# A two-layer encoder with mixture of experts on one Trainium2 core: expert products in float32 on two 64-column halves of the array, instead of float16 parts made on the chip

## The chip, the cores and the metric

The kernel runs on one core of one Trainium2 chip, as one launch. The metric is the device time of that launch in microseconds (us). Two runs of the kernel before gave 2185.94 and 2192.26 us, median 2189.1 us.

## What is computed

Each of two layers mixes tokens (layer 0: neighbourhood attention; layer 1: a bidirectional mLSTM; both with memory cross-attention), projects, normalises, and then runs a mixture of experts over 512 tokens of width 1024. 32 experts per layer, each token goes to two. All arrays are float32. The part that the change is about:

```python
A = N * TOP_K                      # 512 tokens x 2 = 1024 rows
order = jnp.argsort(eid)
...
def expert_block(args):
    xblk, e = args
    h = jax.nn.silu(xblk @ w1[e]) * (xblk @ w3[e])     # 1024 -> 512, twice
    return h @ w2[e]                                   # 512 -> 1024
...
y = jax.ops.segment_sum(yb * row_gate[:, None].astype(yb.dtype), row_tok, num_segments=N)
```

So w1, w3 and w2 of one expert are 2 MB each, 6 MB per expert, and all 32 experts of a layer are read once.

## The kernel before

The program is written in raw engine queues: one list of instructions each for TensorE (PE), VectorE (DVE), ScalarE (ACT), GpSimd (POOL) and SyncE (SP), tied by semaphores. The order within a queue is the order in which the code is written. Loops over experts and over the blocks of an expert are hardware loops whose counts are read from `blk_i`, which the routing writes.

**Blocks.** The rows of one expert are padded to blocks of `CAP` = 64 rows; an expert has at least one block. A block is a gather of 64 rows of `x_rows` from DRAM by POOL (L1899, into `xg`), a turn of them on PE (`turn_rows`, L825), a copy to `xgT` (L1233), the two upward products (`expert` of PE, L844, into PSUM banks 1 and 2), silu and product, a turn of h (L856), its copy `hT` (L1260), the downward product (L865, banks 4 and 5), and a store of `y_blk` to `y_rows` (L936, on SP's queue). While block g is multiplied, block g + 1 is gathered and turned.

**Float16 parts.** Every float32 operand is split into a high and a low float16 part. The 64 rows of the high part and the 64 rows of the low part of x lie side by side as a stationary operand of 128 columns; the weights come as a high and a low moving operand of 512 columns. So w1 takes 8 x 2 matmuls of 512 columns, w3 the same, w2 2 x 4 x 2. The result has its two halves in PSUM partitions 0 to 63 and 64 to 127. ACT copies the upper half out (L1252, L1241) and DVE adds the lower (L1699, L1701, L1692).

**Weights.** A piece (w1, w3 or w2 of one expert, 2 MB, `load_piece`, L925 and L928) lands in one of three staging buffers `staged`. ACT writes its high part (`high_part`, L1076), DVE its low part (`low_part`, L1404, L1407, L1412), both into `parts`, which holds two experts. SP loads a staging buffer again once DVE has made the low part of the piece in it (semaphore `w_low`). In ACT's and DVE's lists the conversion of expert e + 2 follows the blocks of expert e. Pieces of experts 0 and 1 are converted early, between the steps of the output projection (`EARLY`), and the last of them after the store of `x_rows`, which borrows its place. Eight pieces are loaded before the first block is gathered, the ninth right after.

**Around it.** The output projection (`output_projection`, L609) reads w_out in four chunks that SP loads into `AREA` and ACT and DVE split. Then come the first norm (`norm1`), the turn of x (`transposed_x`, L570 with filler products L555), the router's product (L797), the routing on DVE, with two Exp on ACT (L1224, L1226), the scatter of row numbers by POOL (L1881), and the expert stage. After it POOL gathers the results (L1912) once the last `y_rows` store has landed, and `combine_and_norm2` ends the layer. Layer 1's mLSTM has float32 products (L745 and L751 with part of their operands on 64 rows, L765 on 128).

Of the kernel before, what the change touches and what calls it, by code (L numbers as in the profile page):

```python
# [43 lines left out]
P = 128  # L44
# [42 lines left out]
H_SCALE = 8.0  # L87
# [3 lines left out]
DVE_COLS = 1024  # L91
ACT_RUNS = [[(DVE_COLS, 2048), (2048, 4096)], [(0, 2048), (2048, 4096)], [(0, 2048), (2048, 4096)]]
N_RUNS = sum(len(runs) for runs in ACT_RUNS)
# [80 lines left out]
def encoder(nc, x, mem, w_mem_kv, na_w_in, na_rpb, ml_w_in, ml_conv_w, ml_conv_b, ml_gate_b, ml_norm_g, w_out,  # L174
# [3 lines left out]
    with ctx:  # L178
# [17 lines left out]
        x_rows = dram("x_rows", [T, 2 * D], F16)  # L196
# [16 lines left out]
        blk_i = sb("blk_i", [1, 2 * NE + 1], I32)  # L213
        slot_tab = sb("slot_tab", [CAP, MAX_BLOCKS + 2], I32)
        const16 = sb("const16", [P, 3, P], F16)
        ident16, earlier16, ones16 = (const16[:, i, :] for i in range(3))
# [13 lines left out]
        def ring(off, *dims):  # L230
# [5 lines left out]
            elif len(dims) == 3:  # L236
# [58 lines left out]
                 for v in (probT0, probT1)]  # L295
# [4 lines left out]
        staged = [RING[:, 24576 + 4096 * i:24576 + 4096 * (i + 1)] for i in range(3)]  # L300
        parts = [[RING[:, 4096 * (3 * q + i):4096 * (3 * q + i + 1)].bitcast(F16).rearrange("p (a n) -> p a n", a=2)
                  for i in range(3)] for q in range(2)]

        y_got = ring(24576, 2 * TT, D)
        ln2_p = ring(24576 + 8192, 2, D)
# [3 lines left out]
        xg = AREA[0:CAP, 0:1024].bitcast(F16)  # L309
        xgT = AREA[:, 1024:1536].bitcast(F16).rearrange("p (k s) -> p k s", s=P)  # L310
        hs = AREA[0:CAP, 1536:2048]
        h3 = AREA[0:CAP, 2048:2560]
        h_parts = AREA[0:CAP, 2560:3072].bitcast(F16).rearrange("p (a f) -> p a f", a=2)
        hT = AREA[:, 3072:3328].bitcast(F16).rearrange("p (k s) -> p k s", s=P)
        y_blk = AREA[0:CAP, 3328:4352]
# [11 lines left out]
        def chunk_staged(l, n):  # L327
            width = chunks[l][n][3] if n < n_proj[l] else 256
            return chunk_buf[n % 2][:, 0:KT * width].rearrange("p (k f) -> p k f", f=width)

# [49 lines left out]
        h1_full, h3_full, h1_summed, h3_summed = sems("h1_full"), sems("h3_full"), sems("h1_summed"), sems("h3_summed")  # L380
        silu_ready, h_ready_e, h_high, h_low = sems("silu_ready"), sems("h_ready_e"), sems("h_high"), sems("h_low")
        hT_full, hT_ready = sems("hT_full"), sems("hT_ready")
        h1_upper, h3_upper, y_upper = sems("h1_upper"), sems("h3_upper"), sems("y_upper")
        w_high, w_low, x_high, x_low = sems("w_high"), sems("w_low"), sem("x_high"), sem("x_low")
        const16_set, w_first = sem("const16_set"), sem("w_first")
        y_full, y_ready, y_stored = sems("y_full"), sems("y_ready"), sems("y_stored")
        w_in = [sems(f"w_in_l{l}_", 3) for l in range(DEPTH)]
# [23 lines left out]

        EARLY = [(0, 0), (0, 1), (0, 2), (1, 0), (1, 1)]
# [77 lines left out]
        def x_parts(t):  # L490

            return parts[1][2].rearrange("p a (b n) -> p (a b n)", b=2)[:, 2 * D * t:2 * D * (t + 1)]\
                .rearrange("p (a k f) -> p a k f", a=2, k=KT)

        def by_tile(row):

            return row.rearrange("p (f k) -> p k f", k=KT)

# [44 lines left out]
        def _(pe):  # L543
# [276 lines left out]
            def turn_rows(l, g):  # L820

                bank = PS[:, 0, :].bitcast(F16)
                for k in range(KT):
                    for a in range(2):
                        mm = nc.tensor.transpose(bank[:, k * P + a * CAP:k * P + (a + 1) * CAP],  # L825
                                                 xg[:, a * D + k * P:a * D + (k + 1) * P], ident16[0:CAP, 0:CAP])
                mm.then_inc(xgT_full[l], 1)

            def expert(l, e, q):


                n, g0 = blocks_of(pe, e)
                split = pe.to_reg(3 * e + 3)
# [37 lines left out]
            for l in range(DEPTH):  # L871
# [21 lines left out]
                with pe.Fori(0, NE, 2) as e:  # L893
                    for q in range(2):
                        expert(l, e + q, q)
# [1049 lines left out]
```

## Time and profile before

| what | value |
|---|---|
| median of the two runs | 2189.1 us |
| the two runs | 2185.94 and 2192.26 us |
| span of the profiled execution, first to last instruction | 2166.3 us |
| median less that span | 22.8 us |
| mean granted TensorE clock, share of 2.4 GHz | 0.838 |
| blocks: layer 0 / layer 1 | 32 / 36 |
| expert stage of layer 0: first product to first result gather | 371.8 to 985.9 us |
| expert stage of layer 1: first product to first result gather | 1446.2 to 2129.5 us |

The profile gives the span of the execution that it took; its own time beside it is not listed, so the sums in the prediction are made on the span and carried to the median by the 22.8 us that lie around it (19.6 to 26.0 by the two runs). Times in rows are us from the start of the span. A row of a timeline is a start, a duration, the engine, the line of the code, the operation, what it writes and reads, the size, and a count; in brackets, how long the engine had been idle and what ended that. SPq is SyncE's sequencer, which issues transfers; PEld is the weight load of TensorE. In rows of windows the numbers after the window are its length, busy time of the engines asked for with the count of instructions, the granted TensorE clock as a share of 2.4 GHz, the busy share of the 16 DMA engines, and GB/s.

### The profile page before, as it was taken

To read this page: it belongs to the slowest core of one execution; us is meant where nothing else is said; L and a number is where in the kernel's file an instruction comes from. 1 tells how busy PE (TensorE), PEld (TensorE's weight loads), DVE (VectorE), ACT (ScalarE), POOL (GpSimd) and SP (SyncE) were. 2 spreads that over 40 slices of the span, in tenths; PEclk is the share of its full clock that TensorE was granted. 3 is DMA by queue.
4 is the path that set the end of the run, shared out by engine and by line. 5 is a ranking of instruction groups with operands and counts; after the bars stand their busy time and mean duration, and the time that the engine had idled before them with its cause. 6 is when DMAs were issued, how large, how long until landed. Compare 5 with 4: busy or idle time off the path is not lost.

```text
span 2166.3 us, 27575 instructions
## 1 busy us (share of the span) xinstructions
PE 1572.9 (73%) x8892; PEld 830.5 (38%) x8893; DVE 1599.4 (74%) x1700; ACT 1264.6 (58%) x1402; POOL 226.2 (10%) x242
## 2 busy tenths in 40 slices
PE   6969893777777676774998798827777676777771
PEld 5626671333333333332476346613333333333330
DVE  2327894899999999966933447937999998797945
ACT  2215552778888888863433213426888887786842
POOL 1400012000000001003001000120000000000003
PEclk8989996888888888886998579958888888888885
DMA  9340182799999999954331003527899999797923
GB/s 288 109 136 5 42 329 88 276 358 361 362 358 357 361 355 360 361 185 129 118 101 40 1 0 138 236 93 262 331 357 361 358 359 357 253 361 259 356 104 126
DMA packets 122516, 508.62 MB, mean 235 GB/s; under 512 B 21828, under 2 KB 55136, under 8 KB 106080
## 3 DMA queue, kind: packets, MB, share of 16 engines
q1 hardware_dynamic: 111552, 472.71, 60.5%
q0 software_dynamic: 10912, 35.20, 5.2%
q8 instruction: 34, 0.56, 0.1%
q14 instruction: 18, 0.15, 0.0%
HBM read 477.45 MB, written 30.45 MB: 234 GB/s over the span
## 4 chain that ended last, share of the span: by engine, by line
DVE 33%; PE 23%; issue 18%; ACT 10%; DMA 9%; DVEq 3%; SPq 1%; POOL 1%; ACTq 1%; POOLq 0%
DVE RING L1412 13%; PE PS L609 10%; ACT RING L1076 6%; DMA RING<-in_moe_w 5%; PE PS L844 3%; DVE AREA L1692 2%; PE PS L751 2%; PE PS L865 2%; DMA AREA<-in_na_w_in 2%; DVE AREA L1704 2%; DVE AREA L1708 2%; DVE AREA L1699 2%; ACT AREA L1254 2%; PE PS L856 2%; DVEq L482 1%
## 5 line engine op out<-in xcount | busy, mean ns | idle before, releaser
L1412 DVE SCALAR_TENSOR_TENSOR RING<-RING 128x2048 f16<-128x2048 f32 (+1 forms) x384 | 789.1, 2110 | 59.8 <-ACT RING L1076 59.7
L1076 ACT ACTIVATE RING<-RING 128x2048 f16<-128x2048 f32 (+1 forms) x384 | 649.6, 1758 | 55.4 <-DMA RING<-in_moe_w 49.7
L844 PE MATMUL PS<-RING,AREA 128*128 128x512 f16 x2176 | 485.1, 382 | 2.7 <-ACT AREA L1233 2.7
L865 PE MATMUL PS<-RING,AREA 128*128 128x512 f16 x1088 | 383.8, 530 | 49.9 <-issue 49.9
L844 PEld LDWEIGHTS PS<-RING,AREA 128*128 128x128 f16 x2176 | 213.4, 98 | 263.1 <-issue 9.0
L856 PE MATMUL PS<-const,AREA 64*128 64x64 f16 x544 | 35.7, 220 | 302.5 <-DVE AREA L1708 302.5
L865 PEld LDWEIGHTS PS<-RING,AREA 128*128 128x128 f16 x1088 | 133.4, 127 | 276.8 <-issue 244.3
L609 PE MATMUL PS<-RING,XT 128*128 128x256 f16 (+1 forms) x1728 | 188.0, 272 | 12.9 <-DVE RING L1323 9.8
L609 PEld LDWEIGHTS PS<-RING,XT 128*128 128x128 f16 x1728 | 164.4, 99 | 36.9 <-DVE RING L1323 12.4
L609 PE MATMUL PS<-XT,RING 128*128 128x512 f16 x672 | 147.8, 383 | 23.4 <-DVE RING L1323 20.7
L1895 POOL COPY idx_now<-slot_tab 64x1 int32 (+1 forms) x70 | 38.2, 546 | 1094.6 <-PE PS L825 1086.1
L1323 DVE SCALAR_TENSOR_TENSOR RING<-AREA,RING 128x2048 f16<-128x2048 f32 (+1 forms) x31 | 75.2, 2424 | 96.3 <-ACT RING L1045 94.5
L856 PEld LDWEIGHTS PS<-const,AREA 64*128 64x128 f16 x544 | 27.5, 112 | 308.8 <-issue 308.8
L1699 DVE TENSOR_TENSOR AREA<-PS,AREA 64x512 f32<-64x512 f32 x68 | 46.1, 677 | 129.9 <-ACT AREA L1252 129.7
L1252 ACT ACTIVATE AREA<-PS 64x512 f32<-64x512 f32 x136 | 76.8, 587 | 60.2 <-PE PS L844 60.1
L1260 ACT ACTIVATE AREA<-PS 128x512 f16<-128x512 f16 x68 | 40.6, 597 | 114.2 <-PE PS L856 114.2
L609 PEld LDWEIGHTS PS<-XT,RING 128*128 128x128 f16 x672 | 65.9, 98 | 104.2 <-DVE RING L1323 24.1
L1233 ACT ACTIVATE AREA<-PS 128x1024 f16<-128x1024 f16 x70 | 71.6, 1023 | 54.2 <-PE PS L825 52.6
L1045 ACT ACTIVATE RING<-AREA 128x2048 f16<-128x2048 f32 (+1 forms) x31 | 59.2, 1910 | 73.0 <-DMA AREA<-in_na_w_in 46.8
L1241 ACT ACTIVATE AREA<-PS 64x1024 f32<-64x1024 f32 x70 | 71.4, 1021 | 49.9 <-DMA y_rows<-AREA 27.9
L1692 DVE TENSOR_TENSOR AREA<-PS,AREA 64x1024 f32<-64x1024 f32 x70 | 84.6, 1208 | 16.0 <-ACT AREA L1241 16.0
L825 PE MATMUL PS<-const,AREA 64*128 64x64 f16 x1120 | 45.4, 192 | 59.3 <-DMA AREA<-x_rows,idx_now 59.3
(222 smaller groups left out, 1726.2 us busy)
## 6 DMA issues: line engine op xcount, KB each, us to landing
RING<-in_moe_w SPq DMA_DIRECT2D x192, 2048.0 KB, 9.4
y_rows<-AREA SPq DMA_DIRECT2D x70, 256.0 KB, 9.0
AREA<-in_ml_w_in SPq DMA_DIRECT2D x12, 1024.0 KB, 5.3
AREA<-in_na_w_in SPq DMA_DIRECT2D x10, 1024.0 KB, 13.1
AREA<-in_w_out SPq DMA_DIRECT2D x8, 1024.0 KB, 8.0
y_rows<-RING POOLq DMA_DIRECT2D x8, 512.0 KB, 13.7
x_rows<-RING POOLq DMA_DIRECT2D x2, 2048.0 KB, 7.4
RING<-v_rows SPq DMA_DIRECT2D x8, 384.0 KB
```

The costliest lines, as they stand in the source:

```text
L609: mm = nc.tensor.matmul(out, x[:, a, k, :], w[:, b, k, :], start=(k == 0 and n == 0), stop=(k == KT - 1 and n == 2))
L844: mm = nc.tensor.matmul(PS[:, bank, :], xgT[:, k, :], parts[q][piece][:, a, k * FE:(k + 1) * FE], start=(k == 0 and a == 0), stop=(k == KT ...
L856: mm = nc.tensor.transpose(bank[:, k * P + a * CAP:k * P + (a + 1) * CAP], h_parts[:, a, k * P:(k + 1) * P], ident16[0:CAP, 0:CAP])
L865: mm = nc.tensor.matmul(PS[:, 4 + c, :], hT[:, k, :], parts[q][2][:, a, k * D + c * FE:k * D + (c + 1) * FE], start=(k == 0 and a == 0), s ...
L1076: nc.scalar.activation(parts[q][piece][:, 0, lo:hi], staged[piece][:, lo:hi], ACT.Copy, scale=W_SCALE).then_inc(w_high[l], 1)
L1233: nc.scalar.activation(xgT.rearrange("p k s -> p (k s)"), PS[:, 0, :].bitcast(F16), ACT.Copy)\
L1241: nc.scalar.activation(y_blk.rearrange("p (a b) -> p a b", b=512), PS[CAP:P, 4:6, :], ACT.Copy)\
L1252: nc.scalar.activation(dst, PS[CAP:P, bank, :], ACT.Copy).then_inc(upper[l], 1)
L1323: nc.vector.scalar_tensor_tensor(out=chunk_parts(l, n)[:, 1], in0=chunk_staged(l, n), scalar=W_SCALE, in1=chunk_parts(l, n)[:, 0], op0=ALU ...
L1412: ins = nc.vector.scalar_tensor_tensor(out=low[:, lo:hi], in0=staged[piece][:, lo:hi], scalar=W_SCALE, in1=high[:, lo:hi], op0=ALU.mult, o ...
L1692: nc.vector.tensor_tensor(y_v, PS[0:CAP, 4:6, :], y_v, ALU.add).then_inc(y_ready[l], 1)
L1699: nc.vector.tensor_tensor(hs, PS[0:CAP, 1, :], hs, ALU.add).then_inc(h1_summed[l], 1)
```

## The change

The experts' weights are used as they are, in float32. RING is cut into nine pieces of 16 KB per partition, `piece_slot`; three whole experts fit. SP reloads a slot as soon as TensorE has done the last product of that piece for the last block of its expert (`reload`, semaphores `h1_full`, `h3_full`, `y_full`). All conversions of expert weights, of x and of h are gone, and so are the copies and adds that joined the two parts.

x stands alone as a stationary operand of 64 columns. Each product is done as two matmuls: one half of the weight columns goes to PSUM partitions 0 to 63, the other half to partitions 64 to 127 of the same bank. So w1 and w3 take 8 x 2 matmuls of 256 columns each, w2 takes 4 x 2 of 512 columns. `h_blk` and `y_blk` lie on 128 partitions.

ACT does silu out of PSUM, copies `xgT` and `y_blk`, and issues the store of `y_blk` from its own queue; SP stores nothing of the experts any more. Two w_out chunks and the parameters of the first norm are loaded from ACT's queue as well. The copy of x for the gather (`XP`, in XT's place) is made by ACT after the router's product and before its two Exp. Nine pieces are loaded ahead of the first block.

```diff
+PIECE = 4096
+SLOTS = 9
+HF = FE // 2
...
+        def piece_slot(e3, piece):
+
+            j = (3 * e3 + piece + 6) % SLOTS
+            return j, RING[:, PIECE * j:PIECE * (j + 1)]
...
-                        for k in range(KT):
-                            for a in range(2):
-                                mm = nc.tensor.matmul(PS[:, bank, :], xgT[:, k, :],
-                                                      parts[q][piece][:, a, k * FE:(k + 1) * FE],
-                                                      start=(k == 0 and a == 0), stop=(k == KT - 1 and a == 1))
+                        slot, w = slots[piece]
+                        settle(pe)
+                        pe.wait_ge(w_in[slot], landed)
+                        for k in range(KT):
+                            for half in range(2):
+                                mm = nc.tensor.matmul(PS[CAP * half:CAP * half + CAP, bank, 0:HF], xgT[:, k, :],
+                                                      w[:, k * FE + HF * half:k * FE + HF * half + HF],
+                                                      start=(k == 0), stop=(k == KT - 1))
                         mm.then_inc(full[l], 1)
...
-                    pe.wait_ge(h_low[l], now)
...
+                    pe.wait_ge(h_ready_e[l], now)
+                    for c in range(2):
+                        mm = nc.tensor.transpose(PS[:, 3, c * P:(c + 1) * P], h_blk[:, c * P:(c + 1) * P], ident)
...
+                    for k in range(FT):
+                        for half in range(2):
+                            mm = nc.tensor.matmul(PS[CAP * half:CAP * half + CAP, 4, :],
+                                                  hT[:, (k % 2) * P + (k // 2) * CAP:(k % 2) * P + (k // 2) * CAP + CAP],
+                                                  w[:, k * D + FE * half:k * D + FE * half + FE],
+                                                  start=(k == 0), stop=(k == FT - 1))
                     mm.then_inc(y_full[l], 1)
...
+            def reload(l, e, e3):
+
+                last = last_block(e)
+                for piece, used in enumerate((h1_full, h3_full, y_full)):
+                    settle(sp)
+                    sp.wait_ge(used[l], last)
+                    load_piece(l, e + 3, e3, piece)
...
-                with sp.Fori(0, NE - 3) as e:
-                    store_blocks(l, e)
-                    for piece in range(3):
-                        load_piece(l, e + 3, piece)
...
+                with sp.Fori(0, NE - 5, 3) as e:
+                    for e3 in range(3):
+                        reload(l, e + e3, e3)
...
+                for k in range(0, KT, 2):
+                    drain(l, ("x1T", k), XT[:, k, :])
+                wait_full(act, l, ("logitsT", 0))
                 for t in range(TT):
...
+                    nc.scalar.activation(XP[:, t, :].rearrange("p (k f) -> p k f", k=KT), by_tile(X[:, t, :]), ACT.Copy)\
+                        .then_inc(xp_set, 1)
                 rv = routing_views(l)
                 act.wait_ge(gdiff, l + 1)
...
+                with act.Fori(1, end) as g:
+                    nc.scalar.activation(warm, ones[0:1, 0:1], ACT.Silu)
+                    act.wait_ge(h1_full[l], g)
+                    nc.scalar.activation(silu_h, PS[:, 1, 0:HF], ACT.Silu).then_inc(silu_ready[l], 1)
+                    rows_out(g + 1)
                     act.wait_ge(y_full[l], g)
...
+                    act.wait_ge(y_stored[l], g * 16)
+                    nc.scalar.activation(y_blk, PS[:, 4, :], ACT.Copy).then_inc(y_ready[l], 1)
+                    act.wait_ge(y_ready[l], g + 1)
+                    act.dma_start(y_rows[bass.ds(g * CAP, CAP), :].rearrange("s (h n) -> h s n", h=2), y_blk)\
+                        .then_inc(y_stored[l], 16)
...
-                low_part(l, 1, 2, 1)
-                dve.sem_inc(y_full[l], 1)
-                with dve.Fori(0, NE - 2, 2) as e:
-                    for q in range(2):
-                        expert(l, e + q)
-                        for piece in range(3):
-                            low_part(l, e + q + 2, piece, q)
...
                 end = blocks_end(dve)
-                outputs_out(l, end)
+                with dve.Fori(1, end) as g:
+                    dve.wait_ge(h3_full[l], g)
+                    dve.wait_ge(silu_ready[l], g)
+                    nc.vector.tensor_tensor(h_blk, PS[:, 2, 0:HF], silu_h, ALU.mult).then_inc(h_ready_e[l], 1)
+                    dve.wait_ge(hT_full[l], g)
+                    nc.vector.tensor_copy(hT, PS[:, 3, 0:HF]).then_inc(hT_ready[l], 1)
```

TensorE's list, one block of an expert, in the kernel before (sizes are output partitions x columns):

```order
L844 MATMUL PS<-RING,AREA 128x512 x32
L825 MATMUL PS<-const,AREA 128x64 x16
L856 MATMUL PS<-const,AREA 128x64 x8
L865 MATMUL PS<-RING,AREA 128x512 x16
L836 REGISTER_ALU
```

The same place in the changed kernel; L849 is the upward products, L828 the turn of the next rows, L859 the turn of h, L869 the downward product:

```order
L849 MATMUL PS<-RING,AREA 64x256 x32
L828 MATMUL PS<-CF,AREA 128x64 x8
L859 MATMUL PS<-CF,AREA 128x128 x2
L869 MATMUL PS<-RING,AREA 64x512 x8
L838 REGISTER_ALU
```

The sequence of steps is the same; 48 float16 matmuls of 512 columns on 128 output partitions became 32 of 256 and 8 of 512 float32 columns on 64.

ACT's list from the router to the first turn of rows, before (L1220 is the high part of x, L1224 and L1226 the two Exp, L1076 the last early weight conversion, L1233 the first copy of `xgT`):

```order
L1220 ACTIVATE RING<-X 128x1024 x3
L1035 ACTIVATE XT<-PS 128x512 x4
L1220 ACTIVATE RING<-X 128x1024
L1224 ACT_TABLE_LOAD
L1224 ACTIVATE AREA<-AREA 128x16
L1226 ACTIVATE AREA<-AREA 128x4
L1076 ACTIVATE RING<-RING 128x2048 x2
L1233 ACTIVATE AREA<-PS 128x1024
```

And now (L1214 is the copy of x for the gather, L1218 and L1220 the two Exp, L1224 the scaling of x by ALPHA, L1229 the first copy of `xgT`):

```order
L1029 ACTIVATE XT<-PS 128x512 x4
L1214 ACTIVATE XT<-X 128x1024 x4
L1218 ACT_TABLE_LOAD
L1218 ACTIVATE AREA<-AREA 128x16
L1220 ACTIVATE AREA<-AREA 128x4
L1224 ACTIVATE X<-X 128x1024 x4
```

Four copies of x now stand between the copies of the turned x and the first Exp, where one stood.

## Rows read from the trace of the kernel before

**Rows 1.** The page: busy time, share of the span and instructions of each engine.
```profile
PE 1572.9 (73%) x8892; PEld 830.5 (38%) x8893; DVE 1599.4 (74%) x1700; ACT 1264.6 (58%) x1402; POOL 226.2 (10%) x242
```

**Rows 2.** Windows, all engines: PE, PEld, DVE, ACT, POOL busy, clock, DMA, GB/s.
```profile
268.00:312.00 44.00, 44.00 (x376) 37.55 (x375) 39.92 (x47) 22.05 (x14) 0.00 (x0) 1.00 1.02 411
500.00:900.00 400.00, 286.72 (x1521) 126.42 (x1518) 374.64 (x275) 328.84 (x306) 32.75 (x42) 0.84 0.99 360
...
1446.20:2125.00 678.80, 492.06 (x2592) 216.38 (x2592) 556.18 (x421) 501.63 (x486) 53.96 (x71) 0.84 0.83 301
```

**Rows 3.** Timeline of SyncE's sequencer: one expert's loads, then the stage's end.
```profile
600.85 4.58 SPq L925 DMA_DIRECT2D RING<-in_moe_w  x2
...
612.93 0.51 SPq L936 DMA_DIRECT2D y_rows<-AREA  x1
619.86 4.58 SPq L925 DMA_DIRECT2D RING<-in_moe_w  x2
...
932.22 0.39 SPq L928 DMA_DIRECT2D RING<-in_moe_w  x1
...
982.28 0.47 SPq L1017 DMA_DIRECT2D y_rows<-AREA  x1
```

**Rows 4.** Timeline of VectorE, one expert.
```profile
803.14 0.68 DVE L1404 TENSOR_SCALAR RING<-RING 128x1024 f16<-128x1024 f32 x1
...
807.35 11.10 DVE L1412 SCALAR_TENSOR_TENSOR RING<-RING 128x2048 f16<-128x2048 f32 x5 [0.57 <-ACT RING L1076]
...
822.14 0.68 DVE L1404 TENSOR_SCALAR RING<-RING 128x1024 f16<-128x1024 f32 x1
```

**Rows 5.** Windows of 1 us (no engine): clock, DMA share, GB/s.
```profile
615.00:616.00 1.00, 0.50 0.97 217
616.00:617.00 1.00, 0.50 1.01 262
617.00:618.00 1.00, 0.50 1.07 283
```

**Rows 6.** Timeline of TensorE: turns of x and the router's float32 product, layer 1.
```profile
1397.22 1.04 PE L570 MATMUL PS<-CF,X 128*128 128x128 f32 x8
1398.35 7.03 PE L797 MATMUL PS<-XT,wr 128*36 128x512 f32 x16
```

**Rows 7.** Timeline of TensorE: an expert block; the first products of both layers.
```profile
804.67 5.09 PE L865 MATMUL PS<-RING,AREA 128*128 128x512 f16 x16 [0.73 <-issue]
...
371.80 9.92 PE L844 MATMUL PS<-RING,AREA 128*128 128x512 f16 x32 [1.47 <-ACT AREA L1233]
...
1446.21 8.62 PE L844 MATMUL PS<-RING,AREA 128*128 128x512 f16 x32 [1.26 <-ACT AREA L1233]
```

**Rows 8.** Timeline of TensorE: float32 products on 64 rows each, mLSTM.
```profile
1234.11 1.06 PE L745 MATMUL PS<-RING,CF 64*128 64x512 f32 x1
1234.12 1.22 PE L751 MATMUL PS<-RING 64*128 64x512 f32 x1
```

**Rows 9.** Windows, PE busy, clock: stretches of the mLSTM, then one block's float16 products.
```profile
1216.00:1252.00 36.00, 36.00 (x41) 0.50 0.00 0
...
1321.80:1328.80 7.00, 7.00 (x17) 1.00 0.00 0
804.60:809.60 5.00, 4.93 (x17) 0.69 1.03 342
```

**Rows 10.** Timeline of ScalarE, VectorE, GpSimd: router; first gather of results per layer.
```profile
327.90 2.09 ACT L1220 ACTIVATE RING<-X 128x1024 f16<-128x1024 f32 x1
330.00 1.28 ACT L1224 ACT_TABLE_LOAD   x1
...
1412.08 0.16 DVE L1658 TENSOR_REDUCE AREA<-AREA 128x4 f32<-128x16 f32 x1
...
985.90 0.95 POOL L1912 DMA_INDIRECT RING<-y_rows,dest  x1 [32.98 <-DMA y_rows<-AREA]
...
2129.51 0.97 POOL L1912 DMA_INDIRECT RING<-y_rows,dest  x1 [33.86 <-DMA y_rows<-AREA]
```

More of the change, by code:

```diff
@@ L861, in expert @@
                     pe.wait_ge(y_ready[l], now)
-                    for c in range(2):
-                        for k in range(FT):
-                            for a in range(2):
-                                mm = nc.tensor.matmul(PS[:, 4 + c, :], hT[:, k, :],
-                                                      parts[q][2][:, a, k * D + c * FE:k * D + (c + 1) * FE],
-                                                      start=(k == 0 and a == 0), stop=(k == FT - 1 and a == 1))
+                    slot, w = slots[2]
+                    settle(pe)
+                    pe.wait_ge(w_in[slot], landed)
+                    for k in range(FT):
[4 more added lines that the diff above has]
+                                                  start=(k == 0), stop=(k == FT - 1))
                     mm.then_inc(y_full[l], 1)
@@ L1015, in _ @@
+                for e in range(NE - 5, NE - 3):
+                    reload(l, e, e % 3)
+                last = last_block(NE - 3)
+                settle(sp)
+                sp.wait_ge(h1_full[l], last)
+                sp.dma_start(ln2_p[:, 0, :], ln2_g[l:l + 1, :].partition_broadcast(P)).then_inc(ln2_in, 16)
+                sp.dma_start(ln2_p[:, 1, :], ln2_b[l:l + 1, :].partition_broadcast(P)).then_inc(ln2_in, 16)
                 end = blocks_end(sp)
-                sp.wait_ge(y_ready[l], end)
@@ L1017, in _ @@
[L1017 removed]
                 if l + 1 < DEPTH:
[L1019 removed]
+                    sp.wait_ge(y_stored[l], end * 16)
                     for n in range(2):
@@ L1264, in _ @@
-                act.wait_ge(blocks_ready, l + 1)
-                rows_out(1)
-                with act.Fori(0, NE - 2, 2) as e:
-                    for q in range(2):
-                        after = expert(e + q)
-                        for piece in range(3):
-                            if piece == 2:
-                                act.wait_ge(y_full[l], act.to_reg(after))
-                            high_part(l, e + q + 2, piece, q)
-                expert(NE - 2)
-                expert(NE - 1)
@@ L1905, in _ @@
                     gather(g, False)
-                stored = pool.to_reg(16 * (end + 1))
+                stored = pool.to_reg(16 * end)
                 settle(pool)
```

276 lines of the change are left out of this document (81 added, 195 removed).

## The prediction, on record before the changed kernel ran

> **What bounds the kernel now.** I read the page's busy shares first: DVE 74%, PE 73%, ACT 58% [rows 1]. No engine is full, so the stages have to be read apart. The windows show that the two expert stages, 614 and 683 us long (371.8 to 985.9 and 1446.2 to 2129.5), hold 60% of the span. In the steady part of layer 0 DVE is busy 94%, the DMA engines 99%, PE 72% [rows 2]. Next the timeline of loads: an expert's first piece is issued at 600.85, the next expert's at 619.86, a period of 19.0 us [rows 3]. VectorE's timeline gives the same 19.0: from 803.14 to 822.14 it makes the low parts and does the sums of one block, with idle moments of 0.57 us or less [rows 4]. An expert moves three pieces of 2048 KB, a store and a gather of 256 KB, 6.82 MB in all; over 19.0 us that is 359 GB/s, the 360 of the window. So two limits stand side by side, and the question is whether the transfers would go faster if the conversions let them. The best witness is 268 to 312: weight pieces queue there without waiting, and 411 GB/s move for 44 us with DVE and ACT as busy as they were [rows 2]. I read this as: the steady 360 is set by three staging buffers that are handed back in step with DVE. In layer 1 the DMA share over the stage is only 0.83 [rows 2], because each of the four experts with a second block stops conversions and so loads. Last, the stages' ends: in layer 0 the last piece is issued at 932.2, the last store at 982.3 [rows 3], since a landed piece still has two conversions and two experts' blocks ahead of it.
>
> **The transfers, part by part.** With nine slots SP has up to six pieces to load while PE works on one expert, and a slot is free when PE has read it, not when DVE has. The period of a load-bound stage is between 6.82 MB / 411 GB/s = 16.6 us and the 19.0 of today. Just behind a y store (612.9, with the next gather) three windows of 1 us show 217, 262 and 283 GB/s [rows 3, 5], which loses 1.15 us against 411. That part stays, since the same bytes are stored and gathered. I take 17.6, near the lower end because the window of 411 is the row most like the new state.
>
> The Trainium skill (DMA: Bandwidth & Descriptors, "Where 436 GB/s comes from") says that for transfers between HBM and SBUF the HBM side binds at about 358 GB/s per core. By that rule the period would stay 19.0; the stage's 360 agrees with it and the 411 of rows 2 does not.
>
> **TensorE.** The router's float32 product is the nearest row: eight products of 512 columns take 7.03 us at clock 1.00, in 16 records, so 0.88 us for 512 columns [rows 6]; a stationary operand of 36 columns does not make it cheaper. A new block has 32 x 256 + 8 x 512 = 12,288 columns, 24 times 512: 21.1 us one after another. Added are eight turns of x at 1.04 us [rows 6], two of h at 0.3 (the same rows' rate, and a bit) and the wait for the copy hT, 0.73 [rows 7]: 2.1 us. The block therefore takes 21.1 / f + 2.1, where f says how much the two column halves overlap: 12.6 us for f = 2, 23.2 for f = 1. No row of before has two column halves, so f is bounded from both sides by 1 and 2. The nearest rows are float32 products on two halves of the array's rows: L745 and L751 start 0.01 us apart and run together [rows 8]. I take f near 2. It must only exceed 21.1 / (17.6 - 2.1) = 1.36 for the loads to be the bound. Layer 1 has 36 blocks for 32 experts, but the slots ahead keep loads going through a second block.
>
> The Trainium skill (TensorE: Matmul & The Clock Gate, Part 3) gives 2.38 times for three column tiles side by side. No row here has such tiles; a like share for two halves would be an estimate of 1.6, still over 1.36.
>
> **What goes.** On DVE the low parts and sums, on ACT the high parts and copies: 94% and 82% of 19.0 us [rows 2], so 17.8 and 15.6 us per expert. What is left per block is two DVE instructions of 256 columns and three of ACT of at most 512, and they hide under the loads. The last piece needs only its product.
>
> **The start of a stage.** The four copies of x on ACT come before the Exp. In layer 1 the router's product ends at 1405.4 [rows 6]; four copies of 2.09 and a table load of 1.28 [rows 10] and two Exp end near 1415.4, and DVE needs them at 1412.1 [rows 10]: +3.4 us on the way to the gather. The copy xgT of 512 columns is 0.4 shorter. So +3.0 per layer. The x_rows store stays hidden behind the scatter of row numbers. The output projection is bound by PE (44 of 44 us busy, 268 to 312 [rows 2]); taking five early conversions off DVE gives nothing there, and I cost that, ACT's w_out loads and the norm's parameters at nothing; if a w_out chunk came late behind the weight pieces it would cost up to 6 us a layer.
>
> **The sum.** From a stage's first product to its first result gather: first product 6.5 us until its slot is given back (64% of the 9.92 at a clock that begins low [rows 7]; the new w1 product is about as long for f = 2), 29 experts x 17.6 = 510.4, 2 for the way of a transfer (an estimate), 3.9 for the last downward product, 4.4 for its copy and store: 527.2. Layer 0: it starts at 371.8 + 3.0 = 374.8 and gathers at 902.0 instead of 985.9 [rows 10], 83.9 earlier. Layer 1: it starts at 1446.2 [rows 7] - 83.9 + 3.0 = 1365.3; four more blocks bring 4 x 2.2 = 8.8 us of stores and gathers; it gathers at 1901.3 instead of 2129.5 [rows 10]. That is 228.2 us. The span becomes 2166.3 - 228.2 = 1938, and with the 22.8 that lie between span and median 1961 us. In general, time = 940 + 58 x period.
>
> **The rivals.**
> 1. *The transfers stay at 19.0 us.* For it: stage after stage reads 360 at a DMA share of 0.99. Against: 411 at 1.02 [rows 2]. Time 940 + 58 x 19.0 = 2042. Still faster, since the ends of the stages and the second blocks no longer wait.
> 2. *The column halves run one after another* (slower than before). Place: the products L849 and L869. Price: 23.2 us per block, 68 blocks. The stage is then PE's: the span is 884 + 68 x block, 2461, time 2484. It decides from 18.9 us per block on (f under 1.26): there the new time passes the old. For it: both halves feed from the same partitions, unlike rows 8. Against: nothing but rows 8.
> 3. *TensorE runs at its lower clock.* From 1216 to 1252 PE is busy 36 of 36 us with float32 products, half of them on 64 rows, at clock 0.50; the full-height float32 filler at 1321.8 has 1.00; the downward product of a block, which follows the wait for h, gets 0.69 [rows 9]. The new products use all 128 rows, and waits between pieces should be about 2 us, so I expect mostly 1.00. If it stayed at 0.50 with f = 2, the block would take 21.1 + 2.7 = 23.8 and the time be 2525; a mixture, or f near 1.4, ends between 1980 and 2250. Half clock and f = 1 together would give 44.9 a block and 3960.
>
> **How the numbers follow.** Load-bound near 17.6: 0.56 (1875 to 2010). Rival 1: 0.17 (2010 to 2075). A mixed clock or a partial overlap that makes PE the bound but still gains over 2%: 0.05, up to 2145; about the same time: 0.05. Rivals 2 and 3 in full: 0.13. Both together: 0.04. The predicted time is 1961. The range from 1875 to 2140 leaves out the 0.17 of slow cases, and a little at each end. A measurement of this kernel tells about 2% from no change, 2145 to 2233: faster 0.78, same 0.05, slower 0.17.
>
> **What would show it.** Right: the issue of an expert's first piece repeats every 17 to 18 us with GB/s near 390 over the steady part; the product records of the two halves overlap, and a w1 takes about 3.6 us at clock 1.00; the last store follows the last landing by less than 10 us; second blocks leave no gap in the DMA row; PE is the engine that waits. Wrong: a period of 19 with DMA share at 0.99 (rival 1); records of the halves end to end and PE over 95% busy (rival 2); a granted clock of 0.5 in the stage (rival 3); a wait for the first Exp longer than 4 us. The step on which most hangs is f: if it is under 1.26 the sign turns.

## The result and the profile after

The changed kernel takes 2333.9 us (2327.2 to 2340.6, two runs) against 2189.1: the ratio is 1.0665, with a 95% interval of 1.0583 to 1.0747. It is slower by 6.7%, where the prediction was 1961 us and faster. Two traces used further down, of the split store and of the moved w_out chunk, come from executions of 1958.2 and 1956.7 us, slower than the medians of those kernels. The page of the profile after, in its busy shares, its chain of waits (by engine, then by line) and its DMA issues (the last column is us from issue to landing):

```profile
span 2325.0 us, 26129 instructions
PE 1505.8 (65%) x10100; PEld 939.0 (40%) x10101; DVE 495.9 (21%) x972; ACT 439.3 (19%) x780; POOL 192.8 (8%) x243
...
DMA 57%; PE 23%; DVE 10%; ACT 4%; issue 3%; SPq 1%; POOL 1%; ACTq 1%; POOLq 0%; DVEq 0%
...
L849 PE MATMUL PS<-RING,AREA 128*64 128x256 f32 x4352 | 487.3, 382 | 2.5 <-ACT AREA L1229 2.5
...
L859 PE MATMUL PS<-CF,AREA 128*128 128x128 f32 x136 | 35.7, 354 | 523.7 <-DVE AREA L1726 523.5
...
L1726 DVE TENSOR_TENSOR AREA<-PS,AREA 128x256 f32<-128x256 f32 x68 | 28.9, 425 | 1371.6 <-ACT AREA L1238 965.3
L1242 ACT ACTIVATE AREA<-PS 128x512 f32<-128x512 f32 x68 | 40.6, 597 | 1050.7 <-DMA y_rows<-AREA 932.4
...
RING<-in_moe_w SPq DMA_DIRECT2D x192, 2048.0 KB, 15.9
y_rows<-AREA ACTq DMA_DIRECT2D x68, 256.0 KB
```

Everything the change takes away is gone: DVE is down from 74% to 21%, ACT from 58% to 19% [rows 1]. Yet no engine has become full; PE is less busy than before. The chain is 57% DMA, and the group L1242, the copy of y to its buffer, sat idle 932 us until the store of the block before had landed. The reader should stop at this row. It isn't an engine's load, it is a wait for 256 KB. What stands behind it in line: VectorE's L1726 waits 965 us for ScalarE's silu, which is queued behind the y copy, and PE waits 523.5 us for L1726, at the turn of h (L859). Among PE's waits in this trace there is none for a weight piece.

The chain of waits in order of time (start, us, what) names the stores that hold it up. Six of them, between 586 and 755 us:

```profile
586.63 29.14 DMA y_rows<-AREA
616.56 13.79 DMA y_rows<-AREA
631.13 33.47 DMA y_rows<-AREA
675.98 29.04 DMA y_rows<-AREA
705.81 13.99 DMA y_rows<-AREA
720.58 33.94 DMA y_rows<-AREA
```

A store needs 14 to 34 us to land there, where the weights stream beside it; the store of the kernel before landed beside them in 9.5 us at most. At the end of the second stage they don't stream (59 GB/s in 2240 to 2280): the last store is issued at 2279.1, the gathers that need it go at 2287.7, and none of the blocks there waits at L1242. So even alone it takes about 8.5 us, where the last store of layer 0 took 3.6 before (982.3 to 985.9 [rows 3, 10]).

How many DMA engines carry it can be read where nothing else moves. Windows of 1 us (their length, granted clock, DMA share, GB/s); the first two lie behind the store of 616.56, the third in the last store:

```profile
619.00:620.00 1.00, 0.50 1.19 508
620.00:621.00 1.00, 0.50 0.13 51
...
2283.00:2284.00 1.00, 0.50 0.13 47
```

A share of 0.13 of 16 engines is 2 engines. From 620 to 628 the share stays at 0.10 to 0.14 with 37 to 55 GB/s: two engines still work off what they have, and 14 have nothing to do. That the two are the same engines that carry the store is what the last store, which moves alone at 0.13, makes likely.

The windows of the kernel after (us, busy of each engine with its count, granted clock, DMA share, GB/s):

```profile
500.00:900.00 400.00, 226.56 (x1596) 134.26 (x1593) 15.29 (x36) 50.42 (x87) 19.83 (x36) 0.77 0.79 305
1500.00:1850.00 350.00, 200.09 (x1404) 119.18 (x1406) 19.89 (x77) 54.59 (x85) 28.83 (x44) 0.76 0.72 272
```

Where layer 0 moved 360 GB/s at a DMA share of 0.99 [rows 2], it now moves 305 at 0.79 (the first 38 us of the second window lie ahead of layer 1's experts, so that its 272 is too low for the stage; 1600 to 2200 reads 294). The transfers are slower, and by the share of 16 engines they have room. The stage of layer 0 lasts from 385.5 to 1088.0, 702.6 us (614.1 before), that of layer 1 from 1538.4 to 2287.7, 749.3 us (683.3 before).

What PE does when it is left alone is seen on its timeline (start, us, line; in brackets the idle time ahead and its cause):

```profile
399.73 7.11 PE L849 MATMUL PS<-RING,AREA 128*64 128x256 f32 x64
406.77 0.72 PE L828 MATMUL PS<-CF,AREA 64*128 64x64 f32 x8
407.45 0.41 PE L859 MATMUL PS<-CF,AREA 128*128 128x128 f32 x2
408.42 3.65 PE L869 MATMUL PS<-RING,AREA 128*64 128x512 f32 x16 [0.56 <-issue]
411.88 7.11 PE L849 MATMUL PS<-RING,AREA 128*64 128x256 f32 x64
418.92 0.71 PE L828 MATMUL PS<-CF,AREA 64*128 64x64 f32 x8
434.86 0.66 PE L859 MATMUL PS<-CF,AREA 128*128 128x128 f32 x2 [15.24 <-DVE AREA L1726]
436.09 6.06 PE L869 MATMUL PS<-RING,AREA 128*64 128x512 f32 x16 [0.56 <-issue]
```

The block from 399.73 to 411.88 takes 12.15 us; the next one stands 15.24 us before the turn of h, and its downward product then runs 6.06 instead of 3.65 us, at a granted clock of 0.59 (436 to 442) where 412 to 419, ahead of the pause, had 1.00. That is how a late store reaches the loads: store, y copy, silu, h, PE, slots given back late, fewer loads.

### The profile page after: what moved, and what is told of

It reads as the page before. It is cut to its first block, busy times and chain, and to the rows that moved or that the text cites. A ratio compares the mean times of both kernels' runs of the same rounds, so it can differ in the third digit from the quotient of the medians.

```text
span 2325.0 us, 26129 instructions
## 1 busy us (share of the span) xinstructions
PE 1505.8 (65%) x10100; PEld 939.0 (40%) x10101; DVE 495.9 (21%) x972; ACT 439.3 (19%) x780; POOL 192.8 (8%) x243
## 4 chain that ended last, share of the span: by engine, by line
DMA 57%; PE 23%; DVE 10%; ACT 4%; issue 3%; SPq 1%; POOL 1%; ACTq 1%; POOLq 0%; DVEq 0%
DMA y_rows<-AREA 51%; PE PS L614 10%; PE PS L869 4%; DMA AREA<-in_w_out 3%; PE PS L849 2%; DMA AREA<-in_na_w_in 2%; PE PS L756 2%; ACT AREA L1242 2%; DVE RING L1290 1%; DVE X L1395 1%; SPq L977 1%; DVE X L1369 1%; ACT XT L1214 1%; POOL slot_token L1790 1%; DVE X L1367 1%
## 5 line engine op out<-in xcount | busy, mean ns | idle before, releaser
L849 PE MATMUL PS<-RING,AREA 128*64 128x256 f32 x4352 | 487.3, 382 | 2.5 <-ACT AREA L1229 2.5
L849 PEld LDWEIGHTS PS<-RING,AREA 128*64 128x64 f32 x4352 | 359.8, 138 | 145.3 <-issue 41.5
L859 PE MATMUL PS<-CF,AREA 128*128 128x128 f32 x136 | 35.7, 354 | 523.7 <-DVE AREA L1726 523.5
L869 PE MATMUL PS<-RING,AREA 128*64 128x512 f32 x1088 | 317.3, 735 | 38.3 <-issue 34.9
L1726 DVE TENSOR_TENSOR AREA<-PS,AREA 128x256 f32<-128x256 f32 x68 | 28.9, 425 | 1371.6 <-ACT AREA L1238 965.3
L1242 ACT ACTIVATE AREA<-PS 128x512 f32<-128x512 f32 x68 | 40.6, 597 | 1050.7 <-DMA y_rows<-AREA 932.4
L859 PEld LDWEIGHTS PS<-CF,AREA 128*128 128x128 f32 x136 | 16.4, 169 | 530.1 <-issue 527.8
L869 PEld LDWEIGHTS PS<-RING,AREA 128*64 128x64 f32 x1088 | 101.9, 169 | 214.8 <-issue 214.8
L828 PE MATMUL PS<-CF,AREA 64*128 64x64 f32 x560 | 50.4, 231 | 59.9 <-DMA AREA<-x_rows,idx_now 59.9
L828 PEld LDWEIGHTS PS<-CF,AREA 64*128 64x128 f32 x560 | 40.8, 141 | 86.2 <-issue 86.2
L1229 ACT ACTIVATE AREA<-PS 128x512 f32<-128x512 f32 x70 | 40.9, 584 | 152.3 <-PE PS L828 152.3
L1808 POOL DMA_INDIRECT AREA<-x_rows,idx_now x70 | 64.8, 925 | 54.6 <-POOL idx_now L1804 51.6
L560 PE MATMUL PS<-CF 128*128 128x512 f32 (+3 forms) x128 | 51.3, 545 | 0.0
```

What stands on the lines that cost most here:

```text
L560: nc.tensor.matmul(out, ident, CF[:, 0:out.shape[-1]], start=True, stop=True)
L828: mm = nc.tensor.transpose(PS[:, 0, k * CAP:(k + 1) * CAP], xg[:, k * P:(k + 1) * P], ident[0:CAP, 0:CAP])
L849: mm = nc.tensor.matmul(PS[CAP * half:CAP * half + CAP, bank, 0:HF], xgT[:, k, :], w[:, k * FE + HF * half:k * FE + HF * half + HF], start ...
L859: mm = nc.tensor.transpose(PS[:, 3, c * P:(c + 1) * P], h_blk[:, c * P:(c + 1) * P], ident)
L869: mm = nc.tensor.matmul(PS[CAP * half:CAP * half + CAP, 4, :], hT[:, (k % 2) * P + (k // 2) * CAP:(k % 2) * P + (k // 2) * CAP + CAP], w[: ...
L1242: nc.scalar.activation(y_blk, PS[:, 4, :], ACT.Copy).then_inc(y_ready[l], 1)
```

## The experiments

The theories. **A**: the one store of y goes through an access pattern whose outermost dimension is the two column halves (`"s (h n) -> h s n"`), and so only 2 of the core's 16 DMA engines carry it, 128 KB each. **B**: it is slow because ScalarE's queue is served behind SyncE's, which is always full of weight loads. **C**: any store takes long to land, and what is new is that one y_blk makes everything wait for it. The first four kernels tell these apart.

The Trainium skill (DMA: Bandwidth & Descriptors, "Why a DMA increments its semaphore by 16 and not by 1") states the rule behind A: the number of engines is the largest up to 16 that divides the slowest dimension, other than 1, of both access patterns, and on a hardware queue the lowest-numbered engines are taken. By that rule this store has 2 engines and the store of the kernel before, 64 rows outermost, 16. The share of 0.13 above agrees with it for the changed kernel, and so do the rows below.

### Two stores, each with 64 rows outermost

```diff
-act.dma_start(y_rows[bass.ds(g * CAP, CAP), :].rearrange("s (h n) -> h s n", h=2), y_blk)\
-    .then_inc(y_stored[l], 16)
+for h in range(2):
+    act.dma_start(y_rows[bass.ds(g * CAP, CAP), FE * h:FE * h + FE],
+                  y_blk[CAP * h:CAP * h + CAP, :]).then_inc(y_stored[l], 16)
```

(and 32 for 16 where y_stored is counted)

> The changed kernel, its store of y issued as two stores of 64 partitions each (one per half of the columns), so that the outermost dimension of each is 64 rows and not 2 halves; everything else as it is. Theory A (the one store is spread over 2 of the 16 DMA engines, lands 20 to 30 us after its issue, and holds the only y_blk): the wait of the y copy for the store, 932 us in all, falls under 150 us, the period of a block falls to 17.6 to 19.0 us, the time to 1970 to 2070 us. Theory B (the store is slow since ScalarE's queue is served behind SyncE's deeply filled one, whatever its pattern): no change, 2300 to 2345 us, and the wait stays above 800 us. Theory C (any store needs some 9 us or more to land, and with one y_blk that alone holds the block): 2120 to 2250 us.

Measured: 1932.5 us (1917.9 to 1958.2), ratio to before 0.8809 (0.8770 to 0.8848). B and C are out. The window 500 to 900, the issues, and the timeline of ScalarE:

```profile
500.00:900.00 400.00, 307.01 (x2088) 186.57 (x2090) 19.55 (x46) 68.45 (x115) 25.34 (x46) 0.92 1.02 395
```

```profile
RING<-in_moe_w SPq DMA_DIRECT2D x192, 2048.0 KB, 36.9
y_rows<-AREA ACTq DMA_DIRECT2D x136, 128.0 KB, 7.0
```

```profile
614.34 0.60 ACT L1242 ACTIVATE AREA<-PS 128x512 f32<-128x512 f32 x1 [4.08 <-PE PS L869]
615.10 1.13 ACTq L1245 DMA_DIRECT2D y_rows<-AREA  x2
...
631.51 0.60 ACT L1242 ACTIVATE AREA<-PS 128x512 f32<-128x512 f32 x1 [4.08 <-PE PS L869]
```

Same queue, same bytes, same single y_blk: the store lands in 7.0 us, the y copy now waits for PE, and for the store only 8.2 us in all, and 395 GB/s move at a share of 1.02. The last store, alone, has its gather 3.7 us after its issue. Now PE waits for weight pieces (153.6 us, 62 times): the loads are the bound. The block repeats after 17.17 us. The time is below A's 1970 to 2070, and the period below its 17.6 to 19.0.

### Two buffers, with the store as it was

```diff
-y_blk = AREA[:, 2304:2816]
+y_blks = [AREA[:, 2304:2816], AREA[:, 2816:3328]]
...
-with act.Fori(1, end) as g:
+with act.Fori(1, end, 2) as g0:
+    for d in range(2):
+        g, y_blk, stored = g0 + d, y_blks[d], y_stored2[d][l]
```

> The changed kernel with its store as it is (the pattern with 2 halves outermost) but two y_blk buffers, used in turn, each with its own semaphore; so a store has a block more to land. Theory A: the stall of the y copy goes mostly, but two DMA engines still carry 128 KB a block each more than the others (528 KB against 400 KB), which at the 25.7 GB/s per engine of the stretch with 411 GB/s is 20.5 us a block: by 940 + 58 x period 2100 to 2160 us. Theory B: the store gets one block more, but is starved as before: 2180 to 2330 us. Theory C (one buffer is all that is wrong): 1970 to 2050 us.

Measured: 2221.4 us (2207.1 to 2237.1), ratio to before 1.0189 (1.0141 to 1.0238). A second buffer gives back 113 us, by comparison across two sets of runs, and leaves 289 that only the pattern gives back. C is out again. But A missed too, in both of its numbers: the time is over 2160, and the y copy still waited 908.1 us where most of the 932.4 was to go. The chain shows why:

```profile
797.29 46.73 DMA y_rows<-AREA
844.86 41.42 DMA y_rows<-AREA
887.13 40.66 DMA y_rows<-AREA
```

```profile
500.00:900.00 400.00, 240.25 (x1670) 139.55 (x1672) 16.14 (x38) 42.55 (x85) 19.75 (x36) 0.81 0.82 313
```

With twice the time to land in, a store takes over 40 us. This is a backlog and not a latency. The window says the same: at 313 GB/s a block of 6.816 MB takes 21.8 us. If two engines carry the store, each of them moves 393.2 KB of weights, 16.4 of the gather and 131.1 of the store, 540.7 KB in 21.8 us: 24.8 GB/s. In the kernel with split stores all 16 move 426.0 KB in 17.3 us: 24.7 GB/s. The busiest engine carries the same in both. A's 20.5 us came from 528 KB at 25.7 GB/s; with 540.7 at 24.8 its formula gives 940 + 58 x 21.8 = 2204.

### Both

The two edits above together.

> Both edits: two stores of 64 partitions each and two y_blk buffers. Theory A: nothing is left of the y copy's wait, and the weights alone set the period: as with the split alone or up to 30 us below it, 1960 to 2050 us. Theory B: as with two buffers alone, above 2180 us. Theory C: as with two buffers alone, 1970 to 2050 us, but well below the split alone.

Measured: 1925.2 us (1919.4 to 1948.4), ratio 0.8845 (0.8781 to 0.8909), below A's 1960 to 2050. The second buffer adds nothing that can be measured once the store is spread; the window 500 to 900 reads as with the split alone:

```profile
500.00:900.00 400.00, 311.70 (x2076) 188.71 (x2076) 19.55 (x46) 55.33 (x104) 24.90 (x45) 0.91 0.99 388
```

Both versions beat both given kernels, and the split alone is the simpler one.

### The pattern alone, in the kernel before

```diff
-sp.dma_start(y_rows[bass.ds((g - 1) * CAP, CAP), :], y_blk).then_inc(y_stored[l], 16)
+sp.dma_start(y_rows[bass.ds((g - 1) * CAP, CAP), :].rearrange("(s h) n -> h s n", h=2), y_blk)\
+    .then_inc(y_stored[l], 16)
```

> The kernel before with one edit: its store of y (on SyncE's queue) takes even and odd rows of the block as an outermost dimension of 2, so that the rows of y lie in another order in memory (and layer 1 starts from other values); its bytes and its queue stay. Theory A: this pattern alone makes the store slow: two DMA engines carry 128 KB a block more, and the y copy waits: 2240 to 2400 us. Theory B (the queue, not the pattern, is at fault): 2180 to 2210 us. Theory C (landing time of any store): no change, 2180 to 2210 us.

Measured: 2351.9 us in one run, beside 2186.2 for the kernel before. The old kernel, with its own queue, its own buffers and its own arithmetic, loses 166 us by an outermost 2. Layer 0's stage, which the other order of rows does not reach, lasts 700.3 us instead of 614.1. Its window:

```profile
500.00:900.00 400.00, 251.12 (x1324) 110.81 (x1321) 331.60 (x240) 290.76 (x270) 58.94 (x38) 0.79 0.88 314
```

314 GB/s, as in the two-buffer kernel at 313: 540.7 KB in 21.7 us, 24.9 GB/s. Two kernels with little in common in their expert stage have the same limit, and it is the one that A gives. It shows at different waits. Here the store's landing holds the y copy only 114.9 us (27.9 before), and ScalarE waits 195.5 us for weight pieces (49.7 before), since the store lies in the same queue as they; in the two-buffer kernel PE waits for no piece, and the y copy waits 908 us for the store.

### Four instead of two

Two kernels and a third with one buffer more, to see whether it is the number of engines, the bytes or the number of packets that counts. Four quarters of the columns outermost:

```diff
-.rearrange("s (h n) -> h s n", h=2)
+.rearrange("s (h n) -> h s n", h=4)
```

> The changed kernel with one edit: the one store of y has 4 quarters of columns outermost instead of 2 halves (the values of y lie in another order in memory, in pieces of 1 KB). If the count of the outermost dimension is the count of DMA engines that carry the store (theory A), four engines carry 64 KB a block more each, 464 KB against 400 KB: the store lands in about half of the changed kernel's time, 9 to 16 us, the period is 18 to 20 us, the time 1990 to 2110 us. If any outermost dimension other than the partitions makes a store slow in another way: 2250 us or more.

Every fourth half-row outermost:

```diff
-.rearrange("s (h n) -> h s n", h=2)
+.rearrange("s (h n) -> (s h) n", h=2).rearrange("(s a) n -> a s n", a=4)
```

> The changed kernel, its one store of y again over an outermost dimension of 4, now of every fourth half-row of the block (values in another order in memory): 4 engines with 32 packets of 2 KB each, where four quarters of columns gave 4 engines 64 packets of 1 KB each and the changed kernel gives 2 engines 64 packets of 2 KB. One y_blk. If a store lands when its longest list of packets has been served in turn with the weight packets (theory F, the count of packets per engine): it lands in half the time, mostly under 16 us, and the two-engine and four-quarter kernels' waits of the y copy (932 and 767 us) fall under 300; the period is then set by what four engines carry, 475 KB at some 24.5 GB/s each = 19.4 us, time 2050 to 2110 us. If the bytes or the number of engines set the landing (theory G): as with four quarters, 2200 to 2230 us.

Four quarters and two buffers:

> Four quarters of columns outermost and two y_blk buffers. With two halves and two buffers the time was 2221 us, 22.1 us a block, which is 541 KB per engine at 24.5 GB/s. If the bytes of the busiest engines set the period once the buffer does not: 475 KB at 24.5 GB/s = 19.4 us, time 2050 to 2100 us. If each of the 64 packets of an engine costs the same whether it is 1 or 2 KB: as with two halves, 2190 to 2230 us.

Measured, one run each: 2217.0, 2115.5 and 2097.0 us. In the same order, the window 500 to 900 of the four quarters, of the half-rows and of the two buffers:

```profile
500.00:900.00 400.00, 239.58 (x1705) 142.89 (x1705) 16.14 (x38) 57.76 (x99) 20.86 (x38) 0.78 0.86 328
```

```profile
500.00:900.00 400.00, 291.89 (x1906) 159.78 (x1904) 17.83 (x42) 59.26 (x105) 23.04 (x42) 0.84 0.95 363
```

```profile
500.00:900.00 400.00, 275.52 (x1894) 159.22 (x1896) 18.69 (x44) 48.98 (x99) 22.88 (x43) 0.83 0.93 359
```

If four engines carry the store, the busiest move 475.1 KB a block. That gives 22.9, 25.3 and 25.0 GB/s each. So the half-rows and the two buffers fall on the same limit as all kernels above, and the third came out where the bytes had put it (2050 to 2100). The first of the three did not: its 2217.0 lies between the 1990 to 2110 of A and the 2250 of its rival, and its limit is elsewhere. Of the 400 windows of 1 us from 500 to 900, 13 are empty there, so its engines are not busy all the time; the changed kernel, the lowest of the others with 24.2 GB/s, has 13 such windows too. The half-rows and the four quarters with two buffers have none, and their lowest shares, 0.18 and 0.16, are above the 0.13 of two engines. Its stores, and those of the half-rows, in the chain:

```profile
605.88 27.45 DMA y_rows<-AREA
634.11 12.00 DMA y_rows<-AREA
646.90 29.28 DMA y_rows<-AREA
```

```profile
620.50 17.93 DMA y_rows<-AREA
639.22 17.98 DMA y_rows<-AREA
657.98 17.88 DMA y_rows<-AREA
```

The same bytes over the same number of engines, in half as many packets of twice the size, land in 18 us every time instead of 12 to 29, and cost 101 us less. That speaks for packets being served in turn. But the half-rows' y copy still waited 844 us in all, where the theory of packet counts wanted under 300, the landing was over its 16 us, and the time just over its 2110. The rival, 2200 to 2230, is missed by far more. So the bytes of the busiest engines explain the throughput, and how exactly the packets of two queues share an engine, which decides the landing time of one store, stays open.

### Is f really 2?

The split-store kernel with both column halves on the same 64 columns:

```diff
-PS[CAP * half:CAP * half + CAP, bank, 0:HF]
+PS[0:CAP, bank + 4 * half, 0:HF]
...
-PS[CAP * half:CAP * half + CAP, 4, :]
+PS[0:CAP, 4 + 3 * half, :]
```

> The split-store kernel with the two column halves of each product of an expert written to the same 64 columns of the array and partitions 0 to 63 of two PSUM banks, so that they cannot run side by side; the same count and sizes of products (the second halves of h and y are then not what they should be). If the side-by-side halves are what makes a block 12 us (f = 2 against f = 1): the records of a pair follow each other, a block takes 21.1 + 2.1 = 23.2 us, TensorE is over 90% busy in the stages, and by 884 + 68 x block + 23 the time is 2440 to 2500 us. If the array would take two such products at this rate anyway: no change from the split store, 1925 to 1965 us.

Measured: 2561.2 us in one run. PE's timeline (a float32 product leaves two records, so 64 records are the 32 products of w1 and w3, and 16 the 8 of w2):

```profile
602.28 13.98 PE L849 MATMUL PS<-RING,AREA 128*64 128x256 f32 x64
616.19 0.71 PE L828 MATMUL PS<-CF,AREA 64*128 64x64 f32 x8
616.87 0.41 PE L859 MATMUL PS<-CF,AREA 128*128 128x128 f32 x2
617.84 7.05 PE L869 MATMUL PS<-RING,AREA 128*64 128x512 f32 x16 [0.56 <-DVE AREA L1729]
624.73 13.98 PE L849 MATMUL PS<-RING,AREA 128*64 128x256 f32 x64
```

The products of w1 and w3 take 13.98 us against 7.11, those of w2 7.05 against 3.65: 1.97 and 1.93 times. The overlap is real and all but complete, and the block of 22.45 us is near the 23.2 of f = 1. The time lies above the expected 2440 to 2500 since other values of h give layer 1 another routing: 75 blocks in all instead of 68, which by 884 + 75 x 22.45 + 23 would be 2591, and 2570 with the 2 us that lie between span and time (see below).

### What held the kernel before at 19.0 us

```diff
 for lo, hi in ACT_RUNS[piece]:
+    hi = hi if isinstance(e, int) else (lo + hi) // 2
```

(on ScalarE and on VectorE alike, and half of VectorE's own 1024 columns)

> The kernel before, but from the third expert of each layer on VectorE and ScalarE convert only the first half of each of their runs (the other half of the parts keeps an earlier expert's weights, so that the experts' results are not theirs); loads, products and stores stay. Theory D (the conversions, not the transfers, set the 19.0 us and the 360 GB/s): the period falls to between 16.6 and 18.0 us, GB/s to 380 or more, the time to 2060 to 2130 us. Theory E (transfers go at about 360 GB/s here whatever the conversions do): the period stays within 18.5 to 19.0, the time 2140 to 2185 us.

Measured: 2084.6 us (2082.1 to 2088.1), ratio 0.9556 (0.9517 to 0.9595). Its window, and two issues of a first piece nine experts apart on SyncE's queue:

```profile
500.00:900.00 400.00, 301.49 (x1689) 135.16 (x1688) 264.30 (x303) 253.73 (x338) 32.91 (x48) 0.90 0.99 389
```

```profile
594.44 2.44 SPq L925 DMA_DIRECT2D RING<-in_moe_w  x2
...
748.04 2.44 SPq L925 DMA_DIRECT2D RING<-in_moe_w  x2
```

With the same loads and half the conversions, 389 GB/s, which is 17.5 us per expert over the window, and 17.07 over these nine. The conversions held the 19.0, though the DMA share had read 0.99 [rows 2] and still reads 0.99 here. So the share alone did not tell which of the two was the limit.

### The last w_out chunk back on SyncE's queue

```diff
 load_piece(l, e, e, piece)
+if (e, piece) == (0, 2):
+    load_chunk(l, n_proj[l] + 3)
```

(in the kernel with split stores and two buffers, and taken off ScalarE)

> Split store and two buffers, and the last w_out chunk of each layer back on SyncE's queue right behind the third piece of the first expert, where the kernel before has it. If that chunk's late landing (18.1 us of ScalarE's waiting in layer 0, some 15 in layer 1) delays the experts: the waits go under 5 us each and the time falls by 4 to 20 us against split and double, to 1905 to 1921 us. If another chain sets the start of the experts, or the wait only moves into the queue: 1920 to 1932 us.

Measured: 1940.1 us (1921.6 to 1956.7), ratio 0.8860 (0.8794 to 0.8927), against 0.8845 without: no difference that can be told, and a time outside both of the expected ranges. The wait itself is real. In the changed kernel ScalarE sat 18.08 us for that chunk, and with it back on SyncE 8.57 us for PE instead:

```profile
305.37 1.91 ACT L1039 ACTIVATE RING<-AREA 128x2048 f16<-128x2048 f32 x1 [18.08 <-DMA AREA<-in_w_out]
```

```profile
297.21 1.91 ACT L1044 ACTIVATE RING<-AREA 128x2048 f16<-128x2048 f32 x1 [8.57 <-PE PS L615]
```

The output projection of layer 0 then runs 44.8 us without a gap instead of 48.1 with one of 3.4 (both edits, without this one). So the late chunk costs 3.3 us in layer 0. The start of this projection itself differs by more than that between kernels that are the same up to there: 272.3 (the changed kernel), 274.1 (split), 262.3 (two buffers), 264.7 (both) and 273.3 us (this one).

## Why the prediction was wrong

The step that failed is the price of the y store in the period. In the transfers the prediction says of the time behind a store "That part stays, since the same bytes are stored and gathered", and takes 17.6 us. The bytes stayed, the number of engines that carry them did not. The prediction counted the store by its 256 KB, as 3.8% of a block's 6.82 MB, spread like the rest. Two steps fall with it: that the instructions of ACT "hide under the loads" (the y copy waited for its own last store), and the "4.4 for its copy and store" at a stage's end (9.3 us, 2278.4 to 2287.7). The prediction had the line of the diff with the two halves outermost before it and did not ask over how many engines that goes; nor did it list, for the wait on y_stored at the y copy, what is queued behind it. Measured: a period of 22.3 us in layer 0, 14 to 34 us to land, 932 us of waits, and some 400 us of the time, between 2333.9 and the 1932.5 of the split, which were not run side by side. The range's upper end, 2140, had no mechanism of this kind in it.

- *What bounds the kernel before*: right. Conversions halved gave 389 GB/s and 17.1 to 17.5 us; rival 1, with transfers staying at 19.0, is refuted by this and by the 395 GB/s of the split stores. The rule of the Trainium skill that the prediction set against it (DMA: Bandwidth & Descriptors, "Where 436 GB/s comes from": about 358 GB/s on the HBM side) doesn't agree with the trace of the split stores, in which one core passes it by a tenth over 400 us on end.
- *The period*: 17.6 taken. With the store spread it is 17.3 by the window and 17.17 by the timeline. In the changed kernel as given it is 22.3 us (6.816 MB at 305 GB/s) in layer 0; 29 x 22.3 = 647 of that stage's 702.6, so the ends of the stage also cost 56 us where the sum had 17.
- *TensorE*: 12.6 us a block for f = 2, measured 12.15; f itself 1.93 to 1.97. Rival 2 did not come true, and its price was near: 22.45 for 23.2.
- *The clock*: 0.92 in the window of the split stores, and 1.00 at 2240 to 2280 of the changed kernel with PE busy 36.57 of 40 us. The 0.77 of the changed kernel goes with its pauses, as at 436 to 442. Rival 3 did not come true.
- *The start of the stage*: the wait for the first Exp is 2.95 us in layer 1, near the +3.4 worked out. The experts of layer 0 start at 385.5 instead of 371.8 [rows 7], 13.7 later; 8.3 of that are there before the output projection begins, within the spread of 262.3 to 274.1 above, and 3.3 are the w_out chunk that had been costed "at nothing" with a bound of 6.
- *The sum*: 527.2 us for the stage of layer 0 and 536.0 for that of layer 1 were predicted. The kernel with both edits has 521.8 and 533.1, the split alone 524.2 and 534.6. The predicted 1961 is 1.5% above the 1932.5 of the kernel whose store is spread. Of these 28 us, 21 are an error of another kind: the 22.8 "that lie between span and median" do not lie around the span. In every later run the time is 1.8 to 2.3 us more than the span (2327.2 and 2325.0 for the changed kernel), so the profiled execution of the kernel before was a quick one, and 1938 + 2 = 1940 would have been the sum. The sum described the kernel that the change would have been without one rearrangement.
- *The sign*: the rival on the slower side was placed at the products. The mechanism that decided, one transfer over few engines that all loads share, was no rival at all. Of the signs of being wrong that it listed none appeared: the period was 22.3 and not 19, PE was 57% busy in 500 to 900 and not 95%, the clock 0.77 and not 0.5, and the wait for the first Exp 2.95 us and not over 4.

## What to carry to other kernels

Read a new or rewritten DMA by its outermost dimension first and by its bytes second: if that dimension is 2, charge its bytes to 2 engines of 16, add what these carry of every other transfer, and divide by the 24 to 25 GB/s that an engine moved here. That sum gave the period of layer 0 in seven kernels of eight, and 128 KB on each of two engines cost nearly as much as 2 MB spread over all (estimated from 21.8 less 17.3 us at 395 GB/s). To count the engines, look for a window in which only that transfer moves: the DMA share times 16 is their number. Where a transfer is followed by a wait for its landing, price the landing and name what is queued behind the waiting instruction, even if before the change that wait was never seen. A second buffer did little for overloaded engines (908 us of waits instead of 932), and two stores in place of one cost 0.6 us of issue and bought 400.

## What the runs showed of the hardware

- The busiest DMA engine moved 24.2 to 25.3 GB/s, as worked out from the bytes, in seven kernels over three ways of spreading: as 395, 388, 363, 359, 314, 313 and 305 GB/s in all. One fell outside, 22.9, with 64 packets of 1 KB on each of four engines and one buffer.
- The mean DMA share fits that picture in the changed kernel: two engines at 1 and 14 at 409.6 / 540.7 make 0.79, and the window reads 0.79. It fits less well with two buffers (0.82) and in the kernel before with the pattern (0.88), and for four engines, 0.90 worked out, the windows read 0.86, 0.95 and 0.93. Where a store on two engines moves alone the share is 0.12 to 0.14.
- Transfers ran at 395 GB/s for 400 us on one core (365 of it weights), and at a DMA share of 0.99 the rate was 360 in one kernel and 389 in another.
- Float32 products on two halves of 64 columns overlap almost fully (1.93 to 1.97 times) even though both take the same stationary rows of x and run from the same 128 partitions: 32 products of 256 columns in 7.11 us, and 13.98 when on the same columns.
